# Moving one multiply of a gated recurrence from VectorE to GpSimd, from unit 22 of 32 on

## The diff under test

From unit 22 on, VectorE no longer multiplies the gated input by the root. The factor 0.5 goes into the square root (a quarter under it), and GpSimd does the multiplication in `root_times`. It does so for two units in a row: at the head of slots 24, 26 and 28 for the two units before, at the end of slot 29 for units 28 and 29, and in slot 39, the last of its loop, for units 30 and 31, after the four loads of `w_pg`. VectorE's scan then waits for GpSimd (`p_b2`) in place of ScalarE.

```diff
+U_B2 = 22
 def gate_sqrt(u):
     act.wait_ge(p_a2, u + 1)
-    act.activation(out=a2[u % 2][:], in_=a2[u % 2][:], func=AF.Sqrt, scale=-1.0, bias=1.0).then_inc(a_a2, 1)
+    quarter = 0.25 if u >= U_B2 else 1.0
+    act.activation(out=a2[u % 2][:], in_=a2[u % 2][:], func=AF.Sqrt, scale=-quarter, bias=quarter).then_inc(a_a2, 1)
 def lru(u):
-    dve.wait_ge(a_a2, u + 1)
-    dve.wait_ge(v_b1, u + 1)
-    dve.scalar_tensor_tensor(out=h[:], in0=h[:], scalar=0.5, in1=a2[u % 2][:], op0=ALU.mult, op1=ALU.mult).then_inc(v_b2, 1)
-    dve.wait_ge(v_b2, u + 1)
+    if u < U_B2:
+        dve.wait_ge(a_a2, u + 1)
+        dve.wait_ge(v_b1, u + 1)
+        dve.scalar_tensor_tensor(out=h[:], in0=h[:], scalar=0.5, in1=a2[u % 2][:], op0=ALU.mult, op1=ALU.mult).then_inc(v_b2, 1)
+        dve.wait_ge(v_b2, u + 1)
+    else:
+        dve.wait_ge(p_b2, u - U_B2 + 1)
 def decay_sq(u):
     pool.wait_ge(a_a, u + 1)
-    if u >= 2:
+    if u - 2 >= U_B2:
+        pool.wait_ge(p_b2, u - 1 - U_B2)
+    elif u >= 2:
         pool.wait_ge(v_b2, u - 1)
+def root_times(u):
+    pool.wait_ge(a_a2, u + 1)
+    pool.wait_ge(v_b1, u + 1)
+    pool.tensor_tensor(out=xb[u % 4][:], in0=xb[u % 4][:], in1=a2[u % 2][:], op=ALU.mult).then_inc(p_b2, 1)
 # GpSimd's loop, for u in range(NV), NU = 32, NV = 40
     if u == NU + 7:
         pool.wait_ge(d_ret[7], 128)
         for k in range(4, 8):
             load_pg(k)
     if u + 1 < U_4T:
         taps_b(u + 1)
+    if U_B2 + 2 <= u < NU - 2 and u % 2 == 0:
+        root_times(u - 2)
+        root_times(u - 1)
     if u < NU:
         decay_sq(u)
+    if u == NU - 3:
+        root_times(u - 1)
+        root_times(u)
+    if u == NU + 7:
+        root_times(NU - 2)
+        root_times(NU - 1)
```

More of the change, by code:

```diff
@@ L352, in build_nc @@
                                         "hst", "mixB", "var", "sub", "mixA", "h", "pp", "h2", "yadd", "y", "smp", "stA2"))
-        p_zero, p_xadd, p_dB, p_c3, p_c2, p_cb, p_a2, p_mul, p_smp = (
-            sem("p_" + n) for n in ("zero", "xadd", "dB", "c3", "c2", "cb", "a2", "mul", "smp"))
+        p_zero, p_xadd, p_dB, p_c3, p_c2, p_cb, p_a2, p_mul, p_smp, p_b2 = (
+            sem("p_" + n) for n in ("zero", "xadd", "dB", "c3", "c2", "cb", "a2", "mul", "smp", "b2"))
         block = es.enter_context(nc.Block())
```

## What the kernel has to compute

```python
u = _rmsnorm(h, g_norm)
z = u @ w_in                                  # 1024 -> 5120: a_val, a_glu, a_gate, b_x, b_gate
v = a_val * jax.nn.sigmoid(a_glu)
v = silu(layernorm(causal_dwconv(v, 31 taps))) * silu(a_gate)
xb = causal_dwconv(b_x, 4 taps)
r = sigmoid(xb @ w_r + b_r); i = sigmoid(xb @ w_i + b_i)       # block-diagonal, 8 heads of 128
log_a = -8.0 * r * softplus(-lam)
a = exp(log_a)
bx = sqrt(-expm1(2.0 * log_a)) * (i * xb)     # sqrt(1 - a*a) times the gated input
hc = a_t * hc + bx_t                          # recurrence along the sequence
yb = hs * silu(b_gate)
h = h + concat(v, yb) @ w_out
h = h + (p @ w_pe) * sigmoid(h @ w_pg)
y = _rmsnorm(h, g_final)
```

## Baseline

| | |
|---|---|
| time, median of 3 (lowest to highest) | 626.67 us (624.76 to 627.85) |
| profiled execution: its time, its span | 627.8 us, 626.3 us |
| spans of the 8 cores | 618.5 to 626.3 us |
| mean granted TensorE clock of the 8 cores | 0.967 to 0.982 |
| busy in the span: TensorE matmul | 573.1 us (92%) |
| VectorE | 424.6 us (68%) |
| ScalarE | 383.6 us (61%) |
| GpSimd | 280.1 us (45%) |
| share of TensorE in the chain that ended last | 74% |

### One profiled run, no edit

The page is one execution under the profiler, slowest core; times in us unless marked ns, Lnnn a source line. Parts: engine busy times, 40 slices in busy tenths (PEclk is TensorE's granted clock), DMA queues, the critical chain, the costliest instruction groups (busy, mean ns, idle before and its releaser), DMA issues.

```text
span 626.3 us, 11423 instructions; the slowest of 8 cores (618.5 to 626.3 us)
## 1 busy us (share of the span) xinstructions
PE 573.1 (92%) x3174; PEld 277.3 (44%) x3174; DVE 424.6 (68%) x642; ACT 383.6 (61%) x682; POOL 280.1 (45%) x297
## 2 busy tenths in 40 slices
PE   3789999999999999999788879999999999899891
PEld 1224455555555555554344434444444444445340
DVE  0558358888888888888988777463584584373574
ACT  3577377777877777797878889922242443352352
POOL 1237646868786887975223899562200000000000
PEclk9889999999999999999999979999999999799897
DMA  8961953746456483636625969999711611930303
GB/s 171 272 203 23 165 86 66 110 76 95 80 74 110 66 133 51 102 61 104 109 42 76 159 116 161 165 182 232 219 18 44 192 18 34 224 109 1 119 21 139
DMA packets 55245, 69.31 MB, mean 111 GB/s; under 512 B 7984, under 2 KB 33968, under 8 KB 54144
## 3 DMA queue, kind: packets, MB, share of 16 engines
q0 software_dynamic: 23712, 29.93, 33.3%
q1 hardware_dynamic: 31472, 38.65, 23.4%
HBM read 81.30 MB, written 10.83 MB: 147 GB/s over the span
## 4 chain that ended last, share of the span: by engine, by line
PE 74%; DVE 8%; issue 5%; ACT 5%; DMA 5%; SPq 1%; DVEq 1%; POOL 0%; ACTq 0%; POOLq 0%
PE psg L436 28%; PE psg L503 8%; PE psg L539 7%; PE psg L528 7%; PE psg L526 7%; PE psg L472 5%; DMA xf<-xT_p 3%; PE psg L611 2%; PE psg L543 2%; PE psg L461 2%; PE psg L613 2%; DVE hb L1074 2%; DMA ring<-w_in 1%; PE psg L481 1%; PE psg L483 1%
## 5 line engine op out<-in xcount | busy, mean ns | idle before, releaser
L436 PE MATMUL psg<-uT,ring 128*128 128x512 bf16 x896 | 206.8, 381 | 0.0
L436 PEld LDWEIGHTS psg<-uT,ring 128*128 128x128 bf16 x896 | 86.8, 98 | 103.0 <-issue 2.5
L503 PE MATMUL psg<-uT,ring 128*128 128x512 bf16 x256 | 58.0, 388 | 7.1 <-DVE ret L1045 5.1
L528 PE MATMUL psg<-mixB,cvb 128*128 128x512 bf16 x256 | 63.6, 393 | 0.0
L1302 POOL TENSOR_TENSOR asq<-aa 128x512 f32<-128x512 f32 x32 | 33.6, 1051 | 54.5 <-ACT aa L760 54.5
L1051 DVE TENSOR_TENSOR hb<-psg,hb 128x512 f32<-128x512 f32 x32 | 22.0, 687 | 49.2 <-PE psg L526 43.7
L796 ACT ACTIVATE mixB<-hb 128x512 bf16<-128x512 f32 x24 | 15.1, 629 | 65.0 <-DVE hb L1051 65.0
L1278 POOL TENSOR_SCALAR xb<-bxt,cst_sb 128x512 f32<-128x512 bf16 x24 | 35.2, 1468 | 37.0 <-DVE xb L1028 34.3
L735 ACT ACTIVATE th<-psg 128x512 f32<-128x512 f32 x32 | 19.1, 597 | 42.4 <-PE psg L436 36.7
L503 PEld LDWEIGHTS psg<-uT,ring 128*128 128x128 bf16 x256 | 25.3, 100 | 38.8 <-issue 10.7
L1308 POOL TENSOR_TENSOR cv<-cv,accQ 128x512 f32<-128x512 f32 x32 | 39.5, 1267 | 3.1 <-DVE cv L1038 3.0
(11 more groups left out here) (221 smaller groups left out, 1178.1 us busy)
## 6 DMA issues: line engine op xcount, KB each, us to landing
ring<-w_in POOLq DMA_DIRECT2D x40, 256.0 KB, 8.7
T<-taps POOLq DMA_DIRECT2D x32, 320.0 KB, 6.0
xf<-xT_p SPq DMA_DIRECT2D x8, 1024.0 KB, 13.0
hb<-xT_p SPq DMA_DIRECT2D x32, 256.0 KB, 11.0
yT_p<-hb SPq DMA_DIRECT2D x32, 256.0 KB, 2.8
vI<-vch SPq DMA_DIRECT2D x64, 64.0 KB, 3.2
cvb<-cvb SPq DMA_DIRECT2D x56, 64.0 KB, 5.0
cvb<-w_out POOLq DMA_DIRECT2D x12, 256.0 KB, 6.3
```

The lines of the kernel that those rows point to most:

```text
L436: i = pe.matmul(ps[:], lhsT=w[:, kc * 128:(kc + 1) * 128], rhs=uT[:, kc, nt * TN:(nt + 1) * TN], start=(kc == 0), stop=(kc == 7))
L503: i = pe.matmul(ps[:], lhsT=slot_of(p)[:, kc * 128:(kc + 1) * 128], rhs=uT[:, kc, nt * TN:(nt + 1) * TN], start=(kc == 0), stop=(kc == 7))
L528: i = pe.matmul(ps[:], lhsT=wo(kc, m), rhs=mixB[:, kc - 8, s * TN:(s + 1) * TN], start=(k == 0), stop=(k == 15))
```

## Expected

The prediction took TensorE to bound the kernel in the gate phase, with VectorE only having to return banks in time. It summed 626.7 + 8 (stall) + 2.3 (clock) - 0.5 (net gain) = 636.5 us, range 632 to 640.5.

## On the chip

New time over old: 1.0398, so slower.

| | before | after |
|---|---|---|
| time, median | 626.92 us (624.76 to 627.85, 4 runs) | 651.38 us (650.66 to 651.9, 4 runs) |
| ratio after to before | | 1.0398 (95% interval 1.0377 to 1.0419) |
| span of the slowest core | 626.3 us | 649.8 us |
| spans of the 8 cores | 618.5 to 626.3 us | 642.9 to 649.8 us |
| mean granted TensorE clock of the cores | 0.967 to 0.982 | 0.951 to 0.961 |

The kernel became 24.5 us slower. VectorE has ten instructions fewer and yet is busy for 2.5 us more.

What follows compares the result with a forecast made beforehand.

Steps and rivals of the forecast that it cites:

- the place behind the four loads stalls TensorE in the gate phase: Gate phase: unit 30's product waits behind the `w_pg` loads until 413.06 us, so TensorE stands about 8 us before gate 31.
- the scan taken at its old length: Gate phase, unit 30: from scan to `gated(25)` still 2.46 us, so the bank comes free at about 417.7 us.
- the net gain: Units 22 to 29: VectorE saves 0.68 us and a 0.24 us handover a unit, less longer product waits; 0.5 us gained.
- the clock: After TensorE's pause in the gate phase, 4 to 5 us of work at half clock adds 2 to 2.5 us.

## Afterwards

### Why the prediction was wrong

Forecast were 636.5 us, in a range of 632 to 640.5; measured were 651.4. The direction was right, the size was not: 24.5 us slower instead of 9.6.

**The main cause of the measured loss** is that the moved multiply stands in GpSimd's queue behind other work, at two places, and that GpSimd's products stop VectorE's scan. Units 30 and 31 alone on GpSimd cost 15 us (641.5 and 641.8 us against 627.0). Units 22 to 29 alone cost 10 us (637.4 us). Moving the last two products ahead of the four loads gave back 15.5 us, and leaving units 22 and 23, the pair with the other queue, on VectorE as well gave back some 7 us more (about 629 us).

**Right: the place behind the four loads stalls TensorE in the gate phase.** The prediction had the product of unit 30 start when the four loads of `w_pg` are issued, and TensorE stand for 8 us ahead of gate 31, for want of the bank that the tile behind that scan frees. Moving the two products ahead of the loads, with nothing else changed, took the time from 651.4 to 635.9 us and the wait to nothing. With the loads still ahead but GpSimd's work behind the products held back, the wait was 8.78 us, of which 0.79 us was the scan's remaining loss, so the 8 us were right.

**Failed: the scan taken at its old length.** The prediction counted "from scan to `gated(25)` it took 2.46 us", with the scan at 1.28 us as before. In the changed kernel this scan took 6.33 us on the slowest core, and TensorE's wait was 12.84 us, 5 us more than forecast. VectorE's scan reads two tiles from SBUF, and it stood while GpSimd multiplied SBUF tiles: unit 31's product and the four multiplications of the decode state, without a break until 5.2 us after the scan's start. It ended 1.09 us after them. Holding only the four multiplications back cut the scan to 2.07 us, the wait to 8.78 us and the time to 648.2 us.

In the kernel before, 31 of the 32 scans on its slowest core had no GpSimd work on tiles beside them, so their rows at 1.28 us showed the price of a scan alone. The clash itself stood in that trace, at another operation: VectorE's sum over two SBUF tiles (L1003) took 1.48 us instead of 0.68 where GpSimd's square had begun just before it.

```profile
304.65 1.05 POOL L1302 TENSOR_TENSOR asq<-aa 128x512 f32<-128x512 f32 x1 [4.53 <-ACT aa L760]
304.77 1.48 DVE L1003 TENSOR_TENSOR accC<-cv,accC 128x512 f32<-128x512 f32 x1
```

The Trainium skill's "SBUF — State Buffer" (SBUF: two separate sides) says that a VectorE operation with two SBUF inputs and a GpSimd operation that reads SBUF exclude each other for a whole instruction. The traces agree: this scan ended 1.09 us after the end of a GpSimd instruction, where it takes 1.28 us alone. How many instructions it stands for is read from the runs: five on this core, four on five others, and only one on two cores of the kernel with units 30 and 31 alone moved.

**Failed: "the net gain" of 0.5 us in units 22 to 29.** It was a loss of 10 us, measured with these units alone on GpSimd. Two things were left out.

The larger is the queue in slot 24. The forecast took each product to start when its root is there. In slot 24 the root was there at 292.7 us, but two small weight loads, a diagonal matrix and four more loads stood ahead, and the product began at 294.93 us. Counted from the gates of slot 24, the scan came about 2.6 us late. It then took 0.4 us longer beside the second product, VectorE's sum (L1005) took 1.49 us instead of 0.68 beside GpSimd's square, and the next gates came 3.7 us late (11.13 us after those of slot 24 instead of 7.40). After the wait of 5.13 us the clock fell to its lower level, and 16 matmuls took 5.81 us instead of 3.62. Leaving units 22 and 23 on VectorE brought the time from 635.9 to about 629 us. That experiment took the pair as a whole off GpSimd; the order of the queue in slot 24 was not changed by itself, so how much of the 7 us is the queue and how much the clash stays open.

The smaller is the clash in the other pairs. The scan that follows the first product runs beside the second, and took 2.07 to 2.14 us in place of 1.23 to 1.28. It could not be bought back by making the second product wait: that moved the clash to VectorE's next operations, and the kernel took 638 to 640.5 us instead of 635.9. What the clash in these pairs costs by itself was not isolated. With units 24 to 29 on GpSimd the kernel is still 0.33% slower than before (0.16% to 0.50%), so even the pairs without a queue ahead of them bring nothing, although VectorE's multiply is gone from the slots.

**Right in size: the clock.** Forecast were 2 to 2.5 us behind the stall. Gate 31 took 3.57 us instead of 1.73, and the 16 matmuls behind it (8 small ones and 8 full ones) 2.65 us instead of 2.24, together 2.2 us more.

**The sum.** Forecast 8 + 2.3 - 0.5. Measured, on the slowest cores' traces: gate 30 ends 9.0 us late, TensorE waits 12.8 us, and the clock takes 2.2 us, together 24.0 us, where the spans of these two cores differ by 23.5 us and the medians by 24.5. (Core 5, the slowest before, shows 8.0 us in place of the 9.0 in its own two traces, of 23.3 us in all.) Of the 14.9 us that the forecast missed, about 9.5 us lie in the term of -0.5 us and 4.8 us in the term of 8 us. The range was set around the forecast sum and had no room for a slower scan or for a loss in units 22 to 29.

### What to carry to other kernels

Before an operation is moved to a second engine, list what stands ahead of it in that engine's in-order queue in every slot where it runs, the last ones above all, and compare with the time at which its inputs are ready; here two of five places were behind other work, and the products at these two cost about 22 of the 24.5 us, 3 to 4 us of it through the long scan in the gate phase. Then look at what runs beside it: GpSimd work on SBUF tiles stops VectorE operations that read two SBUF tiles, so the duration of such an operation in a trace holds only for the company it had there. A GpSimd that looks idle is a place for such work at best where VectorE reads from PSUM at that time, or waits.

### What the runs showed of the hardware

VectorE and GpSimd do not share when VectorE reads two SBUF tiles and GpSimd multiplies SBUF tiles; one stands until an instruction of the other is through. On every core of the changed kernel each of the five scans that began beside GpSimd's products ended 1.08 to 1.09 us after the end of one of GpSimd's instructions.

When GpSimd takes instructions back to back, the number that VectorE stands for is not fixed. Unit 30's scan stood for five and took 6.33 us on three cores of the changed kernel. On the other five it got in before the last multiplication and took 5.26 to 5.27 us, and that multiplication took 2.0 us instead of 1.1. With only units 30 and 31 moved, it stood for one product on two of the eight cores (2.06 us). With the four multiplications held back, unit 31's scan got in between the second and the third on all eight cores (1.98 to 1.99 us). No run shows what decides this. The timeline of core 0 of the changed kernel:

```profile
418.02 5.26 DVE L1033 TENSOR_TENSOR_SCAN xb<-aa,xb,xb 128x512 f32<-128x512 f32 x1 [9.48 <-POOL xb L1314]
```

It holds the other way too: GpSimd's product took 2.06 to 2.07 us instead of 1.26 when VectorE's multiply of two SBUF tiles had begun 0.1 us earlier, and its four multiplications 6.77 us instead of 4.31. A VectorE addition with one input in PSUM kept its 0.68 us while GpSimd squared an SBUF tile.

A product of two 128x512 f32 tiles took 1.25 us on GpSimd (2.49 us for two) and 0.68 us on VectorE. The Trainium skill's "GPSIMD Engine Reference" (4.1, Engine selection) puts GpSimd at about twice VectorE's time for an elementwise operation with two inputs; the trace agrees roughly, with a factor of 1.8.
